# Copies of the up-projection chunks and of the rotated key, all in ScalarE's row

## The edit

ScalarE copies both token tiles of chunks 8 to 14, and VectorE's `drained` is gone. ScalarE also copies the rotated key to `krT`, ahead of the squares of head 7; chunk 14 now stands ahead of them too. The clearing of the first half of `krT` stays on VectorE, but is moved ahead to half 70.

```diff
@@ ScalarE's row
-            def drained(nth, tiles=range(NT)):
+            def drained(nth):
...
-                for t in tiles:
+                for t in range(NT):
...
                 elif g in (67, 69, 71):
-                    drained(8 + (g - 67) // 2, range(1))
+                    drained(8 + (g - 67) // 2)
...
                 elif g in (72, 73):
-                    drained(g - 61, range(1))
+                    drained(g - 61)
...
-            drained(13, range(1))
+            drained(13)
+            drained(14)
+            bank, free = tp_wait(act, At(use + 28))
+            nc.scalar.activation(krT[64:P, :], bank[64:P, 0:T], ACT.Copy).then_inc(free, 1)
             head_squares(7)
-            drained(14, range(1))
             head_std(1)
@@ VectorE's row
-            def drained(nth):
...
-                V.tensor_copy(dst[:, 1, col:col + width], acc[nth % 2][:, 1, 0:width]).then_inc(acc_free[nth % 2], 1)
...
-                    drained(8 + (g - 67) // 2)
...
                 elif g == 70:
                     latent_lo(24, 4, "g_kv_a", 3)
-                elif g in (72, 73):
-                    drained(g - 61)
+                    V.memset(krT[0:64, :], 0.0)
...
             dve.sem_inc(S("mla_roped"), 1)
-            drained(13)
-            drained(14)
             head_variance(1)
             use += 28
-            bank, free = tp_wait(dve, At(use))
-            V.memset(krT[0:64, :], 0.0)
-            V.tensor_copy(krT[64:P, :], bank[64:P, 0:T]).then_inc(free, 1)
             head_scaled(1)
```

More of the change, by code:

```diff
@@ L1795, in _ @@
             use += 8
-            def drained(nth):
-                name, col, width, nk = first_part(nth)
-                dst = {"w_q_b": q_tok, "w_kv_b": kv_tok}[name]
-                dve.wait_ge(half_used, n.half + first_half[nth] + nk // 2)
-                V.tensor_copy(dst[:, 1, col:col + width], acc[nth % 2][:, 1, 0:width]).then_inc(acc_free[nth % 2], 1)
             def latent_variance(k, width):
```

## The computation

```python
cq = rmsnorm(q_lat, g_q_a[l])
q = (cq @ w_q_b[l]).reshape(b, s, MLA_HEADS, MLA_NOPE_DIM + MLA_ROPE_DIM)     # 512 -> 1536 columns
q_rope = apply_rope(q[..., MLA_NOPE_DIM:], cos_m[:, :, None, :], sin_m[:, :, None, :])
ckv = rmsnorm(kv_lat, g_kv_a[l])
kv = (ckv @ w_kv_b[l]).reshape(b, s, MLA_HEADS, MLA_NOPE_DIM + MLA_V_DIM)     # 256 -> 2048 columns
k_rope = apply_rope(k_pe, cos_m, sin_m)
o_mla = mla_attention(q_nope, q_rope, k_nope, k_rope, v_mla).reshape(b, s, MLA_WIDTH)
```

## Baseline

| | before |
|---|---|
| time, median of 3 (lowest, highest) | 2718.71 us (2711.72, 2719.52) |
| profiled execution: its time, its span | 2719.89 us, 2718.2 us |
| mean granted TensorE clock | 0.99 |
| TensorE matmuls busy | 2594.6 us (95%) |
| TensorE weight loads busy | 2149.9 us (79%) |
| VectorE busy | 1637.7 us (60%) |
| ScalarE busy | 1210.6 us (45%) |
| DMA, mean | 208 GB/s |
| chain that ended last | PE 85%, DVE 8%, DMA 4% |

### Profiler output for the unedited kernel

One profiled execution on the slowest core, in us unless ns is written; L12 is line 12 of the kernel. 1 busy time (PEld: TensorE's weight loads), 2 busy tenths in 40 slices (PEclk: granted clock), 3 DMA queues, 4 the chain that ended last, 5 costly groups with the idle time before them and its releaser, 6 DMA issues.

```text
span 2718.2 us, 30665 instructions
## 1 busy us (share of the span) xinstructions
PE 2594.6 (95%) x11981; PEld 2149.9 (79%) x11981; DVE 1637.7 (60%) x1806; ACT 1210.6 (45%) x1631; POOL 10.8 (0%) x62
## 2 busy tenths in 40 slices
PE   1699889999999999999999999999999999999999
PEld 1578768788888888888888888888888888888887
DVE  7889669777545555555655775556555454455554
ACT  1346453544433444444443664454444344344343
POOL 0000000000000000000000000000000000000000
PEclk9999899899999999999999998999999999999999
DMA  9898429777565556555554583345555555555553
GB/s 398 306 353 315 167 102 365 265 280 279 188 201 196 177 186 214 186 181 192 185 180 158 178 254 132 125 156 186 186 185 187 197 186 186 198 187 190 190 193 139
DMA packets 254815, 566.08 MB, mean 208 GB/s; under 512 B 9967, under 2 KB 25068, under 8 KB 242156
## 3 DMA queue, kind: packets, MB, share of 16 engines
q1 hardware_dynamic: 252164, 562.87, 60.0%
q10 hardware_dynamic: 2538, 1.65, 0.2%
HBM read 562.39 MB, written 2.10 MB: 208 GB/s over the span
## 4 chain that ended last, share of the span: by engine, by line
PE 85%; DVE 8%; DMA 4%; issue 1%; ACT 1%; ACTq 0%; DVEq 0%
PE acc L470 78%; DVE acc_ada L1577 3%; PE tp L494 3%; DVE w_lo L429 2%; DMA w_raw<-in_w_ada_dram 2%; DMA w_raw<-in_w_in_dram 1%; DMA w_raw<-in_w_out_dram 1%; PE sc L3033 1%; ACT w_hi L424 1%; PE sc L3125 0%; PE sc L3124 0%; PE sc L3141 0%; DMA w_raw<-in_w_ff_dram 0%; PE acc L2855 0%; PE sc L2874 0%
## 5 line engine op out<-in xcount | busy, mean ns | idle before, releaser
L429 DVE TENSOR_TENSOR w_lo<-w_raw,w_hi 128x1024 fp32r<-128x1024 f32 (+2 forms) x878 | 1052.8, 1217 | 572.0 <-ACT w_hi L424 563.9
L424 ACT ACTIVATE w_hi<-w_raw 128x1024 fp32r<-128x1024 f32 (+2 forms) x878 | 911.4, 1054 | 876.7 <-PE acc L470 743.3
L470 PE MATMUL acc<-w_hi,h_hi 128*128 128x512 f32 (+2 forms) x2272 | 715.5, 396 | 7.4 <-DVE w_lo L429 6.3
L470 PE MATMUL acc<-w_lo,h_hi 128*128 128x512 f32 (+2 forms) x2272 | 701.3, 390 | 0.0
L470 PE MATMUL acc<-w_hi,h_lo 128*128 128x512 f32 (+2 forms) x2272 | 699.8, 389 | 0.0
L470 PEld LDWEIGHTS acc<-w_lo,h_hi 128*128 128x128 f32 x2272 | 428.6, 189 | 89.2
L470 PEld LDWEIGHTS acc<-w_hi,h_lo 128*128 128x128 f32 x2272 | 428.2, 189 | 88.9
L470 PEld LDWEIGHTS acc<-w_hi,h_hi 128*128 128x128 f32 x2272 | 417.9, 190 | 93.1 <-issue 7.7
L470 PE MATMUL acc<-w_hi,f_hi 128*128 128x512 f32 x864 | 268.7, 392 | 0.0
L470 PE MATMUL acc<-w_hi,f_lo 128*128 128x512 f32 x864 | 266.2, 389 | 0.0
L470 PE MATMUL acc<-w_lo,f_hi 128*128 128x512 f32 x864 | 266.0, 389 | 0.0
(11 more groups left out here) (425 smaller groups left out, 1690.2 us busy)
## 6 DMA issues: line engine op xcount, KB each, us to landing
w_raw<-in_w_ff_dram SPq DMA_DIRECT2D x128, 1024.0 KB, 5.3
w_raw<-in_w_in_dram SPq DMA_DIRECT2D x108, 1024.0 KB, 5.0
w_raw<-in_w_ada_dram SPq DMA_DIRECT2D x96, 1024.0 KB, 7.2
w_raw<-in_w_ffn_gate_dram SPq DMA_DIRECT2D x44, 1024.0 KB, 5.0
w_raw<-in_w_ffn_up_dram SPq DMA_DIRECT2D x44, 1024.0 KB, 5.0
w_raw<-in_w_ffn_down_dram SPq DMA_DIRECT2D x44, 1024.0 KB, 5.0
w_raw<-in_w_out_dram SPq DMA_DIRECT2D x32, 1024.0 KB, 5.8
w_raw<-in_w_up_fox_dram SPq DMA_DIRECT2D x8, 1024.0 KB, 5.0
```

What stands on the lines that cost most here:

```text
L424: nc.scalar.activation(dst, src, ACT.Copy).then_inc(hi_done, 1)
L429: nc.vector.tensor_tensor(dst, src, hi.bitcast(F32), ALU.subtract).then_inc(lo_done, 1)
L470: last = nc.tensor.matmul(acc[b][:, t, 0:width], st[:, kt, t * P:(t + 1) * P], w[:, slot, kt - 2 * j, 0:width], start=(kt == 0 and n == 0) ...
```

## On the chip

Run time stayed within half a per cent, down by 0.16%.

The kernel after takes 2713.53 us (median of 22 runs, 2707.33 to 2718.43), the kernel before, run beside it, 2717.82 us (22 runs, 2708.49 to 2723.47). The ratio is 0.9984 with a 95% interval of [0.9977, 0.9991], which is 2.4 to 6.3 us less.

A forecast was written before the change was run, and what follows sets the result against it. TensorE was taken to bound the whole span, but VectorE some 40 us of it (322 to 362 us). Terms 0.3 + 1.2 + 2.0 = 3.5 us off 2718.7 us gave about 2715 us, range 2708 to 2721 us.

The forecast's parts named there:

- likeliest outcome: Whole kernel: time within 0.3% of before, chance 0.82; faster by over 0.3% had 0.13, slower by over 0.3% had 0.05.
- Chunk 8: Copy after the stage's first chunk: replaced one for one, as ScalarE's second tile precedes the square root VectorE awaits; no gain.
- Chunks 8 to 10 together: Copies up to the third chunk: that chunk ready some 0.6 us earlier, ScalarE through near 346.7 against 347.0 us; 0.3 us kept.
- Chunks 11 and 12: The two copies at 348 and 352 us leave VectorE's row: about 1.2 us kept.
- The tail: From the rotation of the queries on: with chunk and key copies on idle ScalarE, transposes start about 2 us earlier; 2.0 us.
- The square root: ScalarE's root behind the rotation, which waited 4.65 us for VectorE: comes 1.3 us earlier.
- the third turn of transposes: TensorE behind the rotation: no longer waits for the key's copy (5.35 us before); counted within the 2.0 us.
- Slower: ScalarE's doubled 0.60 us copies delay split halves: all seven exposed cost 4.2 - 2.0 = 2.2 us, 2721 us; over 0.3% slower: 0.05.
- The gain reaches the end: Behind the stage nothing else has to be waited for, so the whole 3.5 us shows in the kernel's time.

## Afterwards

### Why the prediction was right, and where it was off

The main cause of the measured gain: VectorE's row of instructions set the pace in most of the stage of the up-projections, and the copies of the accumulators left that row. The stage runs from the first matmul on the query up-projection's input to the first score matmul of the latent attention, and takes 58.66 us instead of 61.85 us in the profiled executions. Of this gain of 3.19 us, 0.27 us are left of the copies of chunks 8 to 10, 1.19 us come from chunks 11 and 12, and 1.73 us from the tail (chunks 13 and 14 and the rotated key).

The whole kernel went from 2717.82 to 2713.53 us, ratio 0.9984 [0.9977, 0.9991], which is 2.4 to 6.3 us; the stage's 3.19 us lie inside. Forecast were 3.5 us less, 2715 us with a range of 2708 to 2721 us, and no difference over 0.3% as the likeliest outcome; time, range and likeliest outcome came out. In part the closeness of the time is luck. The forecast was taken off 2718.7 us, a median of three runs, and 22 runs gave 0.9 us less; single executions of one kernel differ by 10 us and more; and two stretches of the stage differ by up to 0.5 and 0.6 us between kernels with TensorE's clock. The other 1.1 us of the medians' 4.3 us are within the interval, and no stretch of the traces shows them.

- **Chunk 8: no gain was forecast, since ScalarE's second copy delays a square root for which VectorE waits.** This is what happened: VectorE waited 1.55 us for the root instead of 1.08 us, and saved the 0.60 us that its own copy had taken. It reached the running sum behind that step 11.37 us into the stage before and 11.23 us after, a gain of 0.14 us.
- **Chunks 8 to 10 together: 0.3 us were forecast to stay.** The copy of chunk 9 gave 0.60 us: from that running sum to the turn (transposes on TensorE) of the head's values were 12.19 us before and 11.59 us after. With chunk 8's 0.14 us that is 0.74 us. The next step took 0.47 us back: TensorE's chunk 10 took 8.30 us instead of 8.03 us, at a granted clock of 0.79 instead of 0.82 (so it was ready 0.47 us earlier, where the forecast had 0.6 us), and ScalarE's second copy of it 0.20 us. With that one copy put back on VectorE the chunk was followed by VectorE's next split of weights in 2.87 us, and with both copies on ScalarE in 3.06 us. What stayed is 0.74 - 0.47 = 0.27 us. That ScalarE is the one for whom VectorE then waits (2.69 us) was forecast; TensorE's slower chunk, the larger part of the loss, was not in the sum. It is not shown to be the work of the change: in eight kernels this same chunk took 8.03 to 8.63 us, and two of them that are alike up to there differ by 0.21 us. Up to this split the two kernels without the change took 34.45 and 34.66 us and the five with all of it 34.18 to 34.55 us, so the 0.27 us of this pair are as large as the scatter, and that they match the 0.3 us is luck in part.
- **Chunks 11 and 12: 1.2 us forecast.** From the split ahead of them to the rotation of the queries the kernel took 8.83 us before and 7.64 us after; with these two copies alone put back it took 8.83 us again. The 1.19 us are shown.
- **The tail: 2.0 us forecast, 1.73 us measured; this is the term that was mis-sized.** The stretch from the start of the rotation to the first turn of the queries went from 7.01 to 5.26 us, 1.75 us, and the rest of the stage took 11.56 and 11.58 us. The square root was forecast 1.3 us earlier and came 1.19 us earlier, counted from the start of the rotation. The two copies of chunks 13 and 14 are this part: put back alone, they made the stretch 6.44 us long, 1.18 us more. That the third turn of transposes no longer waits for the rotated key, which the prediction counted in, is not a gain by itself: with the key's copy alone put back TensorE waited 2.97 us for it and the stage took 58.70 us, as the square root's path is just as long. The other 0.55 us lie between the variance and the first turn of queries, 1.82 us before and 1.27 us after. Before, the clearing of one half of `krT`, which the prediction let leave VectorE's row and which in fact only moved ahead in it, made the key's copy start 0.23 us later than in the kernel with the key's copy put back. The turn behind it held the queries back by 0.90 us at a granted clock of 0.50 before, and by 0.56 us at 0.86 with the key's copy put back. That these two make up the 0.55 us is argued from the traces; neither was changed alone. At the lower clock the key's copy on VectorE might cost some of it.
- **Slower, by ScalarE's doubled copies on the path of what VectorE waits for.** It happened at two places, with 0.47 us at the square root behind chunk 8 and 0.20 us at the split behind chunk 10, and nowhere outweighed the copies that VectorE saved. A copy took 0.60 us on ScalarE, against 0.69 us for the same shape on VectorE. The Trainium skill, Perfetto Trace Analysis, "Optimizing Scalar/DVE Operations", says that the access overhead on PSUM is about 51 ns for ScalarE and about 125 ns for VectorE and that work may be offloaded to ScalarE where VectorE is saturated; the trace agrees in the direction, with 0.60 against 0.69 us, but these are whole copies, and no run here separates the overhead in them.
- **The gain reaches the end.** The ratio of the timed runs bears this out for the change as a whole. The traces do not add to it: from the first scores to the end of the span before and after take 2343.9 and 2343.7 us, but six further kernels with the same instructions there take 2339.4 to 2343.7 us.

Single parts could not be timed as such: the tail alone and chunks 8 to 12 alone each gave a ratio of 0.9992 [0.9983, 1.0002]. It is the stretches of the traces that tell them apart.

### What to carry to other kernels

Where one engine's row sets the pace for a few tens of microseconds, an instruction moved off it is worth its full time only if the next thing it meets is not another engine: here 1.2 us of 1.2 us came back where VectorE had nothing but its own row ahead, and some 0.3 us of three copies of 0.6 us where ScalarE's square root, TensorE's chunk and ScalarE's rounding came next. A long wait behind an instruction (5.35 us for the key's copy) is no measure of what moving that instruction gives, if another wait ends at the same time. And for changes of 0.1% cut the traces at events that all kernels have and compare stretches; single times of this kernel differ by more than the change. Before a difference in a stretch is read as the change's work, see how far kernels that are alike in it differ: 0.03 us where VectorE's row sets the pace here, and up to 0.6 us where TensorE does.

### What the runs showed of the hardware

The stretch from the first turn of the queries to the first scores takes 11.55 to 11.58 us in four kernels and 12.02 to 12.05 us in the other four, with nothing between. The granted clock of TensorE in it is 0.85 to 0.87 in the first and 0.76 to 0.79 in the second. In all eight the turns begin at a clock of about 0.50, that is 1.2 GHz, after TensorE has stood still: it waited 1.98 us just ahead of them after the change, and 5.35 us ahead of the four transposes before them in the kernel before. What differs is when the clock rises. These are windows of the kernel before, with the columns of the windows above:

```profile
355.00:361.00 6.00, 1.51 (x10) 1.09 (x8) 5.81 (x10) 0.60 (x1) 0.00 (x0) 0.87 1.03 408
361.00:363.00 2.00, 1.14 (x6) 1.14 (x7) 1.92 (x7) 0.79 (x2) 0.00 (x0) 0.50 0.44 184
363.00:366.00 3.00, 3.00 (x14) 2.30 (x14) 1.29 (x3) 1.28 (x2) 0.00 (x0) 0.50 0.00 0
366.00:374.00 8.00, 6.28 (x44) 4.50 (x42) 3.23 (x5) 4.06 (x7) 0.00 (x0) 0.99 0.00 1
```

And these of the kernel with the tail alone changed:

```profile
360.55:365.55 5.00, 4.97 (x22) 4.24 (x23) 2.10 (x5) 1.64 (x3) 0.00 (x0) 0.50 0.12 49
365.55:366.55 1.00, 0.97 (x6) 0.67 (x5) 0.68 (x1) 0.26 (x1) 0.00 (x0) 0.77 0.00 0
366.55:372.60 6.05, 4.41 (x33) 3.13 (x31) 2.08 (x3) 3.52 (x7) 0.00 (x0) 1.00 0.00 0
```

In the first the clock rises a little over 3 us behind the first turn of queries (362.77 us), in the second over 5 us behind it (360.55 us), and the stretch is 0.49 us longer. The length of TensorE's wait does not decide it alone: 2.96 us go with the longer stretch where only the tail is changed, 2.97 us with the shorter one where only the key's copy is put back. What does decide it no run shows. So half a microsecond can come or go here beside what a change does by itself.

The eight profiled executions reached the stage between 307.4 and 314.4 us, a spread of 7 us, with the same instructions ahead of it. TensorE's busy time ahead of it is 215.9 us in the earliest, at a granted clock of 1.00, and 221.9 us in the latest, at 0.98, while the DMA share is 0.87 and 0.85. So by the profile most of the spread, 5.9 us, is the same matmuls taking longer at a lower clock. The timed runs say the same of the whole kernel: of the 22 of after, the four with a mean granted clock of 0.991 took 2716.4 to 2718.4 us, and the fastest, 2707.3 us, had 0.994. Why the clock is lower in one execution than in another, a wait for loads included, no run tested.
